# Log-domain keys in the first mixer, with ScalarE taking the border decay as a bias at the level of 64 tokens

### What does this kernel compute?

```python
log_f = jnp.logaddexp(jnp.log(lb), jnp.log1p(-lb) + jax.nn.log_sigmoid(fz))
k = (1.0 - lb) * jax.nn.sigmoid(-fz)
q = jax.nn.silu(q) * (A_EXPAND ** -0.5)
...
b = jnp.cumsum(gb, axis=2)                          # gb: log_f of one block
rel = b[:, :, :, None, :] - b[:, :, None, :, :]
decay = jnp.exp(jnp.where(causal[:, :, None], rel, -jnp.inf))
scores = jnp.einsum('bhtk,bhsk,bhtsk->bhts', qb, kb, decay)
o = (jnp.einsum('bhts,bhsv->bhtv', scores, vb)
     + jnp.einsum('bhtk,bhkv->bhtv', qb * jnp.exp(b), S))
S_new = (jnp.exp(b_last[:, :, 0, :])[..., None] * S
         + jnp.einsum('bhsk,bhsv->bhkv', kb * jnp.exp(b_last - b), vb))
```

### Which lines change?

The keys are kept as logarithms, with the cumulated decay of the token before added, so that the exponential of (border minus this sum) is already the scaled key, and GpSimd's products (one for each level above 1 token, one for the state's keys) go away. Keys and decays move to a layout by tile (`kb`), and one subtraction reads the lower half of a block from the keys and the upper half from the decays (`exponents_of`). At the level of 64 tokens VectorE's subtraction goes away: ScalarE takes the border as its bias, head by head. The diagonal's keys now come from a subtraction of their own (`own_keys`) and an exponential, and the level of 1 token, which uses them too, comes first in each tile. The cumulative sums run over pairs of prompt tiles and the sample tile instead of over heads, each followed by an addition (`key_exponents`), and the last of them stand after the last eviction before the mixer.

```diff
+        kb = at("kb", [P, 5, NT, HEADS, P], F32, slot(4))
+        kt, bt = kb[:, 0], kb[:, 4]
...
-        HALF = {True: (64, 32, 16, 8, 4, 2, 1), False: (8, 4, 2, 1)}
+        HALF = {True: (1, 64, 32, 16, 8, 4, 2), False: (1, 8, 4, 2)}
...
+        def exponents_of(p, b):
+
+            lower = kt[:, TILES[p]]
+            row = [list(lower.ap[0]), [2 * b, HEADS * P // (2 * b)], [16 * TOK + b, 2], [1, b]]
+            return bass.AP(lower.tensor, lower.offset, row)
...
             def turn_keys(p):
-                pe.wait_ge(kd_scaled, p + 1)
+                pe.wait_ge(kd_exp, p + 1)
                 for h in range(HEADS):
                     mm = pe.transpose(ps[4][:, h * P:(h + 1) * P], ekd[:, h, :], ident[:, :])
                 mm.then_inc(kd_mm, 1)
 
             def diagonal(p):
+                pe.wait_ge(ek_ready, FIRST[p] + 1)
                 for h in range(HEADS):
-                    mm = pe.matmul(ps[5][:, h * P:(h + 1) * P], work[:, 4 + h, cols(p)], work[:, h, cols(p)],
+                    mm = pe.matmul(ps[5][:, h * P:(h + 1) * P], ksc[:, FIRST[p] % 2, h, :], work[:, h, cols(p)],
                                    start=True, stop=True)
                 mm.then_inc(diag_mm, 1)
...
-                if b > 1:
-                    pe.wait_ge(k_scaled, keys_scaled(m))
+                pe.wait_ge(ek_ready, m + 1)
                 if m >= 2:
                     pe.wait_ge(level_in, m - 1)
                 for h in range(HEADS):
-                    key = ksc[:, m % 2, h, 0:last] if b > 1 else work[:, 4 + h, cols(p)][:, 0:last]
+                    key = ksc[:, m % 2, h, 0:last]
...
-            def log_keys(c):
-                z, f = work[:, 4 + 2 * c:6 + 2 * c, :], work[:, 20 + 2 * c:22 + 2 * c, :]
-                dve.wait_ge(logf_ready, c + 1)
-                dve.tensor_tensor(z, f, z, ALU.subtract).then_inc(logf_ready, 1)
-
-            def decay(h):
-                dve.wait_ge(logf_ready, 3 + h // 2)
+            def decay(r):
+
+                dve.wait_ge(logf_ready, 2)
                 dve.wait_ge(reset_ready, 3)
-                dve.tensor_tensor_scan(work[:, 20 + h, :], resetm[:, :], work[:, 20 + h, :], 0.0,
-                                       ALU.mult, ALU.add).then_inc(decay_ready, 1)
+                f, reset = scanned(bt, r), resetm[:, 0:SEQ] if r < 4 else resetm[:, SEQ:SEQ + HEADS * P]
+                dve.tensor_tensor_scan(f, reset, f, 0.0, ALU.mult, ALU.add).then_inc(decay_ready, 1)
+
+            def key_exponents(r):
+
+                dve.wait_ge(decay_ready, r + 1)
+                c = P if r < 4 else SL
+                z, b = (scanned(t, r).rearrange("p (n c) -> p n c", c=c) for t in (kt, bt))
+                dve.tensor_tensor(z[:, :, 1:], z[:, :, 1:], b[:, :, 0:c - 1], ALU.add).then_inc(k_ready, 1)
 
             for j in range(2, BESIDE):
                 if j > 2:
                     low(2 * j + 1, 2 * j + 1)
                 if j == 6:
                     logf(1)
-                    log_keys(0)
-                if j == 7:
-                    log_keys(1)
+                if j in (7, 8):
+                    decay(2 * j - 14)
+                    if j > 7:
+                        key_exponents(2 * j - 15)
+                low(2 * j + 2, 2 * j + 2)
+                for tb in range(NTB):
+                    scaled(unit_out(j, tb), g0 + 3 * j + tb, tb, t0 + 4 * j + 2 + tb)
+                if j == 5:
+                    logf(0)
                 if j in (7, 8):
                     decay(2 * j - 13)
-                low(2 * j + 2, 2 * j + 2)
-                for tb in range(NTB):
-                    scaled(work[:, UNITS[j], tbs(tb)], g0 + 3 * j + tb, tb, t0 + 4 * j + 2 + tb)
-                if j == 5:
-                    logf(0)
-                if j in (6, 7):
-                    decay(2 * j - 12)
+                    key_exponents(2 * j - 14)
 
             def evict(j):
                 for tb in range(NTB):
-                    scaled(work[:, UNITS[j], tbs(tb)], beside_bank(j, tb), tb, t0 + 4 * j + 2 + tb)
+                    scaled(unit_out(j, tb), beside_bank(j, tb), tb, t0 + 4 * j + 2 + tb)
 
             def diff(m):
 
                 p, b = LEVELS[m]
+                if b == 64:
+                    return
                 if m >= 2:
-                    dve.wait_ge(k_scaled, keys_scaled(m - 2))
+                    dve.wait_ge(ek_ready, m - 1)
                     dve.wait_ge(q_scaled, m - 1)
-                bv, ev = blocks(work[:, 20:24, cols(p)], 2 * b), blocks(ediff[:, m % 2], 2 * b)
-                first = 0 if b > 1 else 1
-                mid = bv[:, :, :, b - 1:b].to_broadcast([P, HEADS, P // (2 * b), 2 * b - first])
-                dve.tensor_tensor(ev[:, :, :, first:], bv[:, :, :, first:], mid, ALU.subtract).then_inc(diff_ready, 1)
+                bv, ev = (t.rearrange("p h (n b) -> p (h n) b", b=2 * b) for t in (bt[:, TILES[p]], ediff[:, m % 2]))
+                if b == 1:
+                    dve.tensor_tensor(ev[:, :, 1:], bv[:, :, 1:], bv[:, :, 0:1], ALU.subtract)\
+                        .then_inc(diff_ready, 1)
+                    return
+                mid = bv[:, :, b - 1:b].rearrange("p n (o u) -> p n o u", o=1)\
+                    .to_broadcast([P, HEADS * P // (2 * b), 2, b])
+                dve.tensor_tensor(ev.rearrange("p n (u b) -> p n u b", b=b), exponents_of(p, b), mid, ALU.subtract)\
+                    .then_inc(diff_ready, 1)
+
+            def own_keys(p):
+
+                m = FIRST[p]
+                if m >= 2:
+                    dve.wait_ge(level_mm, m - 1)
+                dve.tensor_tensor(ksc[:, m % 2], kt[:, TILES[p]], bt[:, TILES[p]], ALU.subtract).then_inc(own_diff, 1)
...
-            dve.wait_ge(decay_ready, HEADS)
+            decay(4)
+            key_exponents(3)
+            key_exponents(4)
+            dve.wait_ge(k_ready, 5)
+            dve.tensor_scalar(negm[:, :, :], bt[:, 0:NT - 1, :, 63], -1.0, None, ALU.mult).then_inc(mids_ready, 1)
             dve.wait_ge(q_act, 2)
             dve.wait_ge(setup_done, 3)
             diff(0)
+            own_keys(0)
             diff(1)
             for q in range(1, 5):
...
                     if m + 2 < len(LEVELS):
+                        if q == 7:
+                            own_keys(p + 1)
                         diff(m + 2)
...
-            def key_step(c):
-                z = work[:, 4 + 2 * c:6 + 2 * c, :]
-                act.wait_ge(logf_ready, 3 + c)
-                act.activation(z, z, ACT.Exp).then_inc(k_ready, 1)
-
...
+            def level_queries(m):
+
+                p, b = LEVELS[m]
+                if b == 64:
+                    act.wait_ge(mids_ready, 1)
+                    act.wait_ge(q_scaled, m - 1)
+                    act.wait_ge(ek_ready, m - 1)
+                    for h in range(HEADS):
+                        ins = act.activation(ediff[:, m % 2, h, b:], bt[:, TILES[p], h, b:], ACT.Exp,
+                                             bias=negm[:, TILES[p], h:h + 1])
+                    ins.then_inc(eq_ready, 1)
+                    return
+                ev = blocks(ediff[:, m % 2], 2 * b)[:, :, :, b:]
+                act.wait_ge(diff_ready, diffs(m))
+                act.activation(ev, ev, ACT.Exp).then_inc(eq_ready, 1)
+
+            def level_keys(m):
+
+                p, b = LEVELS[m]
+                if b == 1:
+                    act.wait_ge(own_diff, p + 1)
+                    act.activation(ksc[:, m % 2], ksc[:, m % 2], ACT.Exp, scale=-1.0).then_inc(ek_ready, 1)
+                    return
+                if m >= 2:
+                    act.wait_ge(level_mm, m - 1)
+                    if LEVELS[m - 2][1] == 1:
+                        act.wait_ge(diag_mm, LEVELS[m - 2][0] + 1)
+                if b == 64:
+                    for h in range(HEADS):
+                        ins = act.activation(ksc[:, m % 2, h, 0:b], kt[:, TILES[p], h, 0:b], ACT.Exp,
+                                             bias=bt[:, TILES[p], h, b - 1:b], scale=-1.0)
+                    ins.then_inc(ek_ready, 1)
+                    return
+                act.activation(blocks(ksc[:, m % 2], 2 * b)[:, :, :, 0:b],
+                               blocks(ediff[:, m % 2], 2 * b)[:, :, :, 0:b], ACT.Exp, scale=-1.0).then_inc(ek_ready, 1)
 
             def exponents(m):
-
-                p, b = LEVELS[m]
-                ev = blocks(ediff[:, m % 2], 2 * b)
-                act.wait_ge(diff_ready, m + 1)
-                act.activation(ev[:, :, :, b:], ev[:, :, :, b:], ACT.Exp).then_inc(eq_ready, 1)
-                if b > 1:
-                    act.activation(ev[:, :, :, 0:b], ev[:, :, :, 0:b], ACT.Exp, scale=-1.0).then_inc(ek_ready, 1)
+                level_queries(m)
+                level_keys(m)
...
-                    b = work[:, 20 + h, cols(p)]
-                    ins = act.activation(ekd[:, h, :], b, ACT.Exp, bias=b[:, P - 1:P], scale=-1.0)
```

(132 more changed lines are left out.)

12 lines of the change are left out of this document (1 added, 11 removed).

### What did one profiled run look like?

One profiled execution on the slowest core, in us unless ns is written; L12 is line 12 of the kernel. 1 busy time (PEld: TensorE's weight loads), 2 busy tenths in 40 slices (PEclk: granted clock), 3 DMA queues, 4 the chain that ended last, 5 costly groups with the idle time before them and its releaser, 6 DMA issues.

```text
span 2669.7 us, 45385 instructions
## 1 busy us (share of the span) xinstructions
PE 2625.6 (98%) x17820; PEld 2555.8 (96%) x17820; DVE 1845.3 (69%) x3102; ACT 937.5 (35%) x1550; POOL 261.6 (10%) x246
## 2 busy tenths in 40 slices
PE   9999999999999999999999999999999999999998
PEld 8989999999999999999888999999999999999998
DVE  3548985697777779788323755445787777779787
ACT  4414454433232324345322211213533232334344
POOL 3134325100000000000000330001100000000000
PEclk9999999999999999999999999999999999999999
DMA  4111002222222248633111111112222222248533
GB/s 155 40 32 56 24 19 65 97 62 75 75 75 75 75 142 289 232 129 125 39 49 52 47 40 40 43 43 63 91 74 78 74 77 73 78 157 301 204 129 138
DMA packets 236722, 249.01 MB, mean 93 GB/s; under 512 B 13099, under 2 KB 176116, under 8 KB 236276
## 3 DMA queue, kind: packets, MB, share of 16 engines
q1 hardware_dynamic: 236500, 246.36, 28.6%
q10 hardware_dynamic: 32, 0.01, 0.0%
HBM read 202.12 MB, written 44.20 MB: 92 GB/s over the span
## 4 chain that ended last, share of the span: by engine, by line
PE 86%; DVE 8%; issue 2%; ACT 2%; DMA 1%; SPq 0%; DVEq 0%; POOL 0%; ACTq 0%; POOLq 0%
PE banks L1563 34%; PE banks L1644 15%; PE banks L1018 11%; PE banks L1690 7%; PE banks L1043 6%; PE banks L1208 3%; PE banks L1494 1%; PE banks L1068 1%; DMA fraw<-in_w_out_ffn 1%; PE banks L1243 1%; PE banks L1515 1%; PE banks L1146 1%; PE banks L1749 1%; DVE qsc L1917 1%; DVE xs L2253 1%
## 5 line engine op out<-in xcount | busy, mean ns | idle before, releaser
L1563 PE MATMUL banks<-cx,fh 128*128 128x288 f32 x2816 | 486.9, 294 | 1.2 <-issue 0.4
L1563 PEld LDWEIGHTS banks<-cx,fh 128*128 128x128 f32 x2816 | 411.6, 188 | 3.1 <-ACT cw L3317 1.6
L1563 PE MATMUL banks<-cw,fh 128*128 128x288 f32 x2112 | 364.9, 294 | 10.4 <-ACT fh L3306 4.8
L1563 PEld LDWEIGHTS banks<-cw,fh 128*128 128x128 f32 x2112 | 308.6, 188 | 12.5 <-issue 7.7
L1563 PE MATMUL banks<-cx,fl 128*128 128x288 f32 x1408 | 300.0, 294 | 0.0
L1644 PE MATMUL banks<-ysh,fh 128*128 128x288 f32 x1232 | 262.8, 294 | 2.2 <-DVE xs L2465 1.1
L1644 PE MATMUL banks<-ysh,fl 128*128 128x288 f32 x1232 | 262.9, 294 | 0.0
L1644 PE MATMUL banks<-ysl,fh 128*128 128x288 f32 x1232 | 262.3, 294 | 0.0
L3306 ACT ACTIVATE fh<-fraw 128x512 fp32r<-128x512 f32 x220 | 138.4, 631 | 341.7 <-PE banks L1563 289.2
L1563 PE MATMUL banks<-cw,fl 128*128 128x288 f32 x1056 | 225.0, 294 | 0.0
L1563 PEld LDWEIGHTS banks<-cx,fl 128*128 128x128 f32 x1408 | 224.4, 187 | 0.0
(11 more groups left out here) (434 smaller groups left out, 5177.0 us busy)
## 6 DMA issues: line engine op xcount, KB each, us to landing
fraw<-in_w_out_ffn SPq DMA_DIRECT2D x264, 256.0 KB, 3.4
fraw<-in_w_in_ffn SPq DMA_DIRECT2D x176, 256.0 KB, 4.3
y_scratch<-gate SPq DMA_DIRECT2D x44, 576.0 KB, 3.3
raw<-in_w_uv_c SPq DMA_DIRECT2D x64, 256.0 KB, 2.8
yb<-y_scratch SPq DMA_DIRECT2D x10, 1440.0 KB, 9.1
raw<-in_w_in_ab SPq DMA_DIRECT2D x40, 256.0 KB, 2.9
raw<-in_w_out_c SPq DMA_DIRECT2D x32, 256.0 KB, 2.7
xs<-x_scratch SPq DMA_DIRECT2D x2, 2304.0 KB, 10.2
```

What stands on the lines that cost most here:

```text
L1563: mm = pe.matmul(bank[:, M0 + c * CH:M0 + (c + 1) * CH], w[:, pos % RING, k * P:(k + 1) * P], x[:, m, part, c * CH:(c + 1) * CH], start=fi ...
```

### What were the times without the change?

| | |
|---|---|
| time, median of 3 runs | 2671.25 us (2671.22 to 2673.91) |
| the profiled execution | 2671.41 us, span 2669.7 us |
| TensorE busy | 2625.6 us (98%) |
| VectorE busy | 1845.3 us (69%) |
| ScalarE busy | 937.5 us (35%) |
| GpSimd busy | 261.6 us (10%) |
| chain that ended last | TensorE 86%, VectorE 8%, ScalarE 2%, issue 2% |
| mixer of layer 1 | about 131 to 421 us of the span |

### What did the forecast say?

TensorE was taken to set the pace in the mixer, waiting for a VectorE with hardly any slack. A gain of 10 us less 7 us at the entry gave -3, so 2668 us, from 2659 to 2677.

### Faster or slower?

The kernel now needs 0.93% more time.

| | before | after |
|---|---|---|
| time, median of 6 runs | 2671.70 us | 2696.78 us (2694.81 to 2699.21) |
| ratio, 95% interval | | 1.0093 [1.008, 1.0106] |
| span of the profiled execution | 2669.7 us | 2695.7 us |

What follows compares the result with a forecast made beforehand.

Steps and rivals of the forecast that it cites:

- ScalarE gets more instructions, one per head, but has room: In the mixer's tiles: ScalarE can take the added instructions, one for each head; no time was charged for them.
- ScalarE's longer series delays the query factors: Mixer tiles: little of the 10 us returns, entry wait stays whole, time near 2677 us; no chance of its own.
- The entry: Between last eviction and mixer's first difference: scans 3.4 plus additions 3.2, 6.6 us; with the diagonal's exponential, 7 us charged.
- The gain of about 10 us: Nine mixer tiles: without GpSimd's products VectorE runs faster; 1.1 us a tile allowed, as TensorE limits much of the relief.

### Why was the prediction wrong?

The forecast was 2668 us: 10 us gained from a VectorE that GpSimd no longer slows, less 7 us lost at the mixer's entry. Measured were 2696.78 us against 2671.70 us before.

**The main cause is where ScalarE waits.** The change has ScalarE write the scaled keys straight into the buffer that TensorE reads. ScalarE so took over a wait that had been GpSimd's (99.6 us before, where GpSimd had little else to do): in the changed kernel it stood 74.3 us until TensorE had let go of that buffer, in the middle of its list. ScalarE had stood still longer before, 115.8 us for VectorE's differences, so the length of its waiting is not the point: these differences could come before TensorE had multiplied the level of two before, and the new wait ends only after it has. The squares that TensorE needs for the norms, and the high parts that VectorE needs for the pooling branch, stood behind it. In prompt tile 6 the squares began 0.43 us ahead of the tile's first product in the kernel before, and 4.50 us behind it in the changed one. With those key exponentials put at the end of each step, and no instruction and no wait taken out, the kernel took 2672.71 us: 24.1 of the 25.1 us came back, although 7.6 us were still lost at the entry. From prompt tile 2 to the output projection the changed kernel had lost 15.8 us against the kernel before; with the other order it gained 9.8.

**The step that failed: "ScalarE gets more instructions, one per head, but has room".** Its share of busy time did leave room, 13.28 of 27.00 us in a middle stretch. But the question was not how much it does: with the level of 64 tokens put back to two exponentials of ScalarE in place of eight, and VectorE's subtraction with it, only 3.4 us came back. The forecast looked at the durations that move to ScalarE and not at the semaphores that move with them. The rival in the forecast, "ScalarE's longer series delays the query factors", named the right engine with the wrong reason, and put the end at 2677 us, 20 us too low.

**The entry was right in size.** Forecast were 7 us for the sums and additions that stand between the last eviction and the first difference. The sums and additions took 6.45 us where 6.6 were added up, TensorE's first product of the mixer came 7.48 us later, and with the sums moved ahead of that eviction 8.1 us came back. These 8.1 us also hold the clock's fall behind the wait, which the forecast did not have.

**The gain of about 10 us was there, and hidden.** The query products did fall from 580 to 434 ns. With the sums moved ahead of the last eviction, the key exponentials at the end of ScalarE's steps and the pooling's low parts two steps later on VectorE, all the change's arithmetic kept, the kernel took 2660.87 us, 11.0 us under the kernel before. Prompt tiles 2 to 6 took 126.57 us in place of 134.26, with TensorE busy all the time: 1.5 us a tile, where 1.1 had been allowed. The trace of before shows what slowed VectorE: a query product that takes 0.42 us alone took 1.48 us beside a GpSimd product of the state's keys, one of those that the change removes, and ended 0.28 us after it; TensorE waited 1.32 us for the result. The timeline of the kernel before, in prompt tile 3:

```profile
257.38 1.43 POOL L3739 TENSOR_TENSOR ekd<-ekd,work 128x512 f32<-128x512 f32 x1
257.61 1.48 DVE L1917 TENSOR_TENSOR qsc<-work,ediff 128x256 f32<-128x256 f32 x1
...
259.14 1.08 PE L1243 MATMUL banks<-qsc,ksc 128*124 128x64 f32 x8 [1.32 <-DVE qsc L1917]
```

The Trainium skill, page "SBUF — State Buffer", section "SBUF: two separate sides", says that a VectorE instruction with two SBUF inputs and a GpSimd one that reads SBUF exclude each other for the whole instruction; the first two of these rows agree. What part of the 11.0 us is GpSimd's absence was not tried by itself, and the kernel before was not tried with ScalarE's and VectorE's lists in such another order, so it stays open how far the agreement in size is luck.

**The clock was left out.** After TensorE had stood still about 7 us at the entry, and 3.43 and 2.71 us in the last two tiles amid shorter waits, its granted clock fell to 0.50 (1.2 GHz) for some microseconds each time. This is part of why the last two tiles lost 12.1 us on two waits of about 3 us: 7.4 us were TensorE standing still longer, and 4.7 us the same matmuls being busy longer at a mean clock of 0.89 in place of 1.00. With the pooling's low parts moved two steps later on VectorE alone, the two tiles took 51.68 us, as in the kernel before (51.75 us), and the kernel 11.7 us less. The Trainium skill, page "TensorE: Matmul & The Clock Gate", section "Part 1: The HAM clock gate", describes such a fall to half rate after idle time; the three falls agree, and where the waits were gone the clock stayed up. A fall in the sample stage of the kernel before, to 0.59 between 160 and 164 us, came while TensorE was busy throughout by the profile; its cause stays open.

### What carries over to other kernels?

When work moves from one engine to another, its semaphore waits move with it: ask what the new engine will wait for at that point, and what stands behind it in its order. An engine at half load can still be what holds the kernel if it waits in the middle of its list for an engine that in turn waits for what comes next. Put an instruction that must wait for a buffer to come free behind those that others need soon, and give the prediction a price for TensorE's clock wherever it foresees a wait of several microseconds.

### What did the runs show of the hardware?

A scan on VectorE took about twice as long as an addition of the same length: 2.28 us for 1,024 fp32 elements against 1.19 us for 1,016. Taking the border as a bias was not cheap: eight exponentials of 128x64 took about 0.33 us each (four in a row 1.05 us), while the two of 128x256 that they replace took 0.42 us each. The Trainium skill, page "ScalarE: Activation LUTs", section "What ACT_TABLE_LOAD costs", gives 280 ns plus 0.833 ns for each element with a bias that is a pointer operand, which by estimate is 333 ns for 64; the trace has 335 and 333 ns:

```profile
L3089 ACT ACTIVATE ksc<-kb 128x64 f32<-128x64 f32 x32 | 8.5, 335 | 2.2 <-PE banks L1266 2.2
L3068 ACT ACTIVATE ediff<-kb,negm 128x64 f32<-128x64 f32 x32 | 8.4, 333 | 0.0
```
